# A streaming hybrid block: the first stage cut into halves of 256 tokens, and the up projections taken in pairs

**Trace summary.** How to read it: one execution, slowest core, us unless ns; L and a number is a source line. 1 busy time by engine, 2 the same in 40 slices (tenths; PEclk the granted TensorE clock), 3 DMA queues, 4 the chain that set the end, 5 groups by cost and what they waited for, 6 DMA issues and landing times.

```text
span 403.4 us, 10827 instructions; the slowest of 8 cores (398.2 to 403.4 us)
## 1 busy us (share of the span) xinstructions
PE 380.7 (94%) x4578; PEld 280.9 (70%) x4578; DVE 215.1 (53%) x537; ACT 177.1 (44%) x364; POOL 134.9 (33%) x154
## 2 busy tenths in 40 slices
PE   1999999999999899999999889999999999999995
PEld 1867787788965467767688678676766777676773
DVE  0396989976879538666495322112321665665201
ACT  3664588689675442484805444062113110111021
POOL 1173677888335230028556967100000000000000
PEclk9999999999999899999999999999999999999999
DMA  7997613132003232379343997999999999999101
GB/s 194 303 311 236 246 66 104 53 106 71 36 2 108 70 115 84 106 253 317 117 149 102 280 376 269 300 338 309 333 341 338 323 329 329 341 333 343 63 3 39
DMA packets 23995, 82.08 MB, mean 203 GB/s; under 512 B 3270, under 2 KB 4326, under 8 KB 23820
## 3 DMA queue, kind: packets, MB, share of 16 engines
q1 hardware_dynamic: 22950, 78.56, 59.1%
q0 software_dynamic: 784, 2.82, 1.9%
q10 hardware_dynamic: 214, 0.03, 0.0%
HBM read 78.50 MB, written 2.89 MB: 202 GB/s over the span
## 4 chain that ended last, share of the span: by engine, by line
PE 75%; DVE 12%; ACT 6%; issue 4%; DMA 1%; POOL 1%; ACTq 0%; DVEq 0%
PE pg L840 58%; PE pm L840 12%; PE pg L960 2%; ACT L1844 1%; DMA t_kvT<-in_x_dram 1%; ACT t_tmp L1844 1%; POOL t_WL L2261 1%; DVE t_XL L1324 1%; ACT t_WH L1844 1%; PE pm L1147 1%; DVE t_tmp L1573 1%; DVE pg L1380 1%; DVE t_past L1311 1%; DVE t_xbT L1784 1%; DVE t_hE L1755 1%
## 5 line engine op out<-in xcount | busy, mean ns | idle before, releaser
L2261 POOL TENSOR_TENSOR t_WL<-t_raw,t_WH 128x512 fp32r<-128x512 f32 (+1 forms) x30 | 55.8, 1877 | 39.5 <-ACT t_WH L1844 39.2
L840 PE MATMUL pg<-t_more_raw,t_xw 128*32 128x128 f32 (+1 forms) x1056 | 62.2, 311 | 0.0
L840 PEld LDWEIGHTS pg<-t_more_raw,t_xw 128*32 128x32 f32 (+1 forms) x1056 | 42.4, 119 | 15.8 <-issue 5.2
L840 PE MATMUL pg<-t_XH,t_WH 128*128 128x512 f32 (+1 forms) x120 | 49.5, 412 | 1.0 <-DVE t_XL L1324 0.8
L840 PE MATMUL pg<-t_WH,t_XH 128*128 128x512 f32 x128 | 45.2, 413 | 3.8 <-DVE t_Kn L1334 1.7
L840 PE MATMUL pg<-t_XL,t_WH 128*128 128x512 f32 (+1 forms) x120 | 46.8, 390 | 0.0
L2430 POOL TENSOR_TENSOR t_yrow<-t_x_pk,t_w_final 128x384 f32<-128x384 f32 x1 | 1.0, 998 | 129.8 <-ACT t_yrow L1844 129.8
L840 PE MATMUL pg<-t_XH,t_WL 128*128 128x512 f32 x112 | 43.7, 390 | 0.0
L1844 ACT ACT_TABLE_LOAD x27 | 34.6, 1283 | 1.7 <-PEq L2557 1.3
L840 PEld LDWEIGHTS pg<-t_WH,t_XH 128*128 128x128 f32 x128 | 24.1, 188 | 10.3 <-issue 2.1
L840 PE MATMUL pg<-t_raw,t_XO 128*80 128x512 f32 (+1 forms) x64 | 29.6, 563 | 0.0
(11 more groups left out here) (328 smaller groups left out, 702.0 us busy)
## 6 DMA issues: line engine op xcount, KB each, us to landing
t_more_raw<-in_weights_dram SPq DMA_DIRECT2D x86, 512.0 KB, 14.1
t_raw<-in_weights_dram SPq DMA_DIRECT2D x48, 512.0 KB, 4.7
t_kvT<-in_x_dram SPq DMA_DIRECT2D x4, 512.0 KB, 8.8
t_tmp<-in_mem_prompt_dram SPq DMA_DIRECT2D x1, 1024.0 KB, 11.1
t_memT<-in_mem_cols_dram SPq DMA_DIRECT2D x1, 1024.0 KB, 13.5
t_Kn<-in_cache_mem_k_dram SPq DMA_DIRECT2D x1, 1024.0 KB, 6.5
t_Vn<-in_cache_mem_v_dram SPq DMA_DIRECT2D x1, 1024.0 KB, 7.3
out_dram<-t_Kn POOLq DMA_DIRECT2D x1, 1024.0 KB, 12.2
```

The lines of the kernel that those rows point to most:

```text
L840: return pe.matmul(out, lhsT, rhs, start=start, stop=stop, skip_group_check=within)
L2261: q = pool.tensor_tensor(low_of(n)[:, m], buffer(n)[:, m], high_of(n)[:, m].bitcast(F32), ALU.subtract)
```

**Old kernel.**

| | us |
|---|---|
| profiled execution, its own time | 405.3 |
| its span, slowest core | 403.4 (cores 398.2 to 403.4) |
| TensorE matmul busy | 380.7 (94%) |
| VectorE, ScalarE, GpSimd busy | 215.1, 177.1, 134.9 |
| TensorE busy in 0 to 5, 5 to 10, 20 to 25 | 0.00, 1.86, 4.27 |
| TensorE busy in each 10 us from 310 to 390 | 10.0 |
| start of one group's transposes to the next's in the up stage | 5.97 (329.12 to 335.09) |
| granted TensorE clock of the stretches looked at | 1.00 |

**Computes.**

```python
def rmsnorm(x, w):
    xf = x.astype(jnp.float32)
    y = xf * lax.rsqrt(jnp.mean(xf * xf, axis=-1, keepdims=True) + RMS_EPS)
    return (y * w.astype(jnp.float32)).astype(x.dtype)
...
    proj = h @ w_in
    a_qkv, a_z, a_b, a_a, b_x, b_gate, c_q, c_f, c_i, c_g = jnp.split(proj, splits, axis=-1)
    # a_*: gated delta rule; b_*: RG-LRU; c_*: HGRN2; then
    out = jnp.concatenate([o_a, y_b, o_c], axis=-1) @ w_out
...
def layer(l, x, mem_k, mem_v, a_conv, a_s, b_conv, b_h, c_s, f_conv):
    # mixing_block, x + mix
    # memory_cross_attention: softmax over 256 memory rows, 4 heads
    # conv_ffn: (silu(gate) * val) @ w_down, where [gate, val] = conv(h @ w_up) + b, D_FF = 2816
```

**Change tried.** The first stage is done for tokens 0 to 255 and then for 256 to 511. VectorE scales the tile itself (two halves of 512 columns) in place of making a diagonal, and TensorE turns it with pure transposes. High and low parts, the gates and the first b_x projection are formed at 256 columns, in the order 0, 2, 4, 6, 1, 3, 5, 7 of the contraction blocks, and two blocks share a PSUM bank, so that an odd block's high part waits for the even block's low part. The last two x tiles are asked for after the second block of weights. Both halves of a w_k or w_v result are evacuated right behind their last matmul. The up groups are taken as one, and then five pairs: the first-row matmuls of both, then the other rows of both, then the transposes of both, with four PSUM banks in turn. The last block of key transposes moves behind the first softmax.

```diff
     elif _kind in ("q", "bg_cq", "z", "c_g"):
         BANK[_g] = int(_kind in ("bg_cq", "c_g"))
         TURN_BANK[_g] = 2
+        _used = (BANK[_g],)
+    elif _kind == "up":
+        BANK[_g] = _i % 4
+        TURN_BANK[_g] = 4 + (_i + 2) % 4
+        _used = (BANK[_g],)
+    elif _kind == "down":
+        BANK[_g] = (3, 0)[_i]
...
+UP_TURNS = [(0,)] + [(i, i + 1) for i in range(1, FB, 2)]
+
+KT_BANK = (2, 3, 2, 0)
+
+K_ORDER = (0, 2, 4, 6, 1, 3, 5, 7)
...
-                got += [("part", g, n, k)] + low
-                if kind in ("w_k", "w_v") and n == LAST_SLOT[g] and k == 0:
-                    got.append(("half", g))
+                got.append(("part", g, n, k))
+                if kind in ("w_k", "w_v") and n == LAST_SLOT[g]:
+                    got.append((("half", "post")[k], g))
+                got += low
                 low = []
...
-    out += [("x", 0), ("x", 1), ("w", 0, 0, 1), ("low", 0, 0, 1), ("x", 2), ("x", 3), ("split", 0), ("split", 1), ("w", 1, 0, 1), ("low", 1, 0, 1)]
-    out += [("split", k) for k in range(2, KC)] + [("w", 2, 0, 1), ("low", 2, 0, 1), ("pasts",), ("consts", 0)]
-    out += first[:5] + got[:2] + first[5:] + [("post", 0)] + got[2:6] + [("exps",)] + got[6:] + [("own",)]
+    def opening(h):
+
+        gates, bx = ([("opening", g, h, k) for k in K_ORDER] for g in range(2))
+        high = [("split", h, k) for k in K_ORDER]
+        if h == 0:
+            high[2:2], high[6:6] = [("x", 2)], [("x", 3)]
+            return high[:3] + gates[:1] + high[3:5] + gates[1:3] + high[5:8] + gates[3:5] + bx[:2] + high[8:] + gates[5:] + bx[2:]
+        high[4:4] = [("w", 2, 0, 1), ("low", 2, 0, 1)]
+        return high[:2] + gates[:1] + high[2:4] + bx[:1] + high[4:] + [x for k in range(1, KC) for x in (gates[k], bx[k])]
+
+    out += [("x", 0), ("x", 1), ("w", 0, 0, 1), ("low", 0, 0, 1), ("w", 1, 0, 1), ("low", 1, 0, 1)]
+    out += opening(0) + opening(1) + [("pasts",), ("consts", 0)]
+    out += first[KC:] + [("post", 0), ("exps",)] + got[KC:] + [("own",)]
...
-    fill += narrow("w_k", 1) + narrow("w_v", 0) + parts("w_v", 1)
-
-    fill.append(("post", G_OF[("w_v", 1)]))
+    fill += turned("z")[1][1:] + turned("c_g")[1][1:] + wk[4:8] + [("l2", 4)] + wk[8:12] + [("l2r",)] + wk[12:17] + [("l2q",)] + wk[17:]
+    fill += parts("w_k", 1) + parts("w_v", 0) + parts("w_v", 1)
...
-            out.append(fill[f])
             now += STEP_COST.get(OUTS[fill[f][1]][0], 0.86) if fill[f][0] == "part" else 0
-            ready[fill[f]] = now + 1.5
             tiles = tiles and fill[f][0] != "part"
-            f += 1
+            evacuated = True
+            while evacuated:
+                out.append(fill[f])
+                ready[fill[f]] = now + 1.5
+                f += 1
+                evacuated = f < len(fill) and (fill[f][0] == "half" or fill[f][0] == "post" and OUTS[fill[f][1]][0] in ("w_k", "w_v"))
...
-    late = [("xt", 2, 1), ("rstd", 2)]
-    for i in range(FB):
-        got = parts("up", i)
-        n = -1 if i else 3
-        out += got[:n] + late + got[n:] + turned("up", i)[0]
-        late = turned("up", i)[1]
+    late = [("xt", 2, 1)]
+    for some in UP_TURNS:
+        tops = [x for i in some for x in two("up", i)[0]]
+        n = len(tops) if some[0] else 3
+        out += tops[:n] + late + tops[n:] if some[0] else tops[:n] + late + tops[n:6] + [("rstd", 2)] + tops[6:]
+        for i in some:
+            out += two("up", i)[1] + turned("up", i)[0]
+        late = [turned("up", i)[1][x] for x in range(2) for i in some]
...
-        def x_bank(k):
-            return bank(k) if k < 4 else pm[:, k - 4, :]
+        def x_bank(h, k):
+
+            b = bank(2 + k // 2) if h and k < 4 else pm[:, k // 2 - 2 * h, :]
+            return b[:, L // 2 * (k % 2):L // 2 * (k % 2 + 1)]
+
+        def x_half(h):
+            return slice(L // 2 * h, L // 2 * (h + 1))
...
-                for c in (2 * n, 2 * n + 1) if n < 2 else ():
+                for c in {0: (0, 1), 2: (2, 3)}.get(n, ()):
                     sp.dma_start(x_nat[:, c, :], x[c * P:(c + 1) * P, :]).then_inc(x_loaded[c], 16)
-                if n == 1:
+                if n == 3:
...
-                if kind == "up" and i >= 2:
-                    pe.wait_ge(*post_dve.at(g - 2, "val2"))
+                if kind == "up" and i >= 4:
+                    pe.wait_ge(*post_dve.at(g - 4, "val2"))
...
-                pe.wait_ge(x_loaded[c], 16)
-                pe.wait_ge(*norm_dve.at(c, "diag"))
+                h, t = c // 2, slice(c % 2 * P, c % 2 * P + P)
                 for k in range(KC):
-                    q = mm(x_bank(k)[:, c * P:(c + 1) * P], x_nat[:, c, k * P:(k + 1) * P], heads(NS[:])[:, c, :])
-                    if c == TILES - 1:
-                        q.then_inc(*feed_pe.did(0, f"x{k}"))
+                    if k % 4 == 0:
+                        pe.wait_ge(*norm_dve.at(c, f"half{k // 4}"))
+                    if c == 2 and k == 4:
+                        pe.wait_ge(*feed_dve.at(0, "lo3"))
+                    q = pe.transpose(x_bank(h, k)[:, t], x_nat[:, c, k * P:(k + 1) * P], ident[:])
+                    if c % 2:
+                        q.then_inc(*feed_pe.did(h, f"x{k}"))
+
+            def opening(g, h, k):
+
+                t, first, last = x_half(h), k == K_ORDER[0], k == K_ORDER[-1]
+                if first:
+                    pe.wait_ge(*low_ready(g))
+                if g == 0:
+                    pe.wait_ge(*feed_dve.at(h, f"lo{k}"))
+                    both = gate_parts(None)[:, k]
+                    mm(bank(BANK[0])[0:16, t], both.rearrange("p x n -> p (x n)"), XH[:, k, t], first, False)
+                    q = mm(bank(BANK[0])[0:8, t], both[:, 0, :], XL[:, k, t], False, last)
+                else:
+                    wh, wl = (by_k(w, "b_x")[:, k, :] for w in (high_of(1), low_of(1)))
+                    mm(bank(BANK[1])[:, t], wh, XH[:, k, t], first, False)
+                    mm(bank(BANK[1])[:, t], wh, XL[:, k, t], False, False)
+                    q = mm(bank(BANK[1])[:, t], wl, XH[:, k, t], False, last)
+                if h and last:
+                    q.then_inc(slot_done, 1)
...
-                if j >= 2:
-                    pe.wait_ge(*kt_act.at(j - 2, "t"))
+                if j == 2:
+                    pe.wait_ge(*kt_act.at(0, "t"))
+                if j == 3:
+                    pe.wait_ge(*at_act.at(0, "exp1"))
...
-                v.tensor_scalar(heads(NS[:])[:, c, :], ident[:], rstd_tok[:, c:c + 1], None, ALU.mult).then_inc(*norm_dve.did(c, "diag"))
-
-            def split(k):
-                v.wait_ge(*feed_act.at(0, f"hi{k}"))
-                v.scalar_tensor_tensor(XL[:, k, :], x_bank(k), col("mix", k), XH[:, k, :].bitcast(F32), ALU.mult,
-                                       ALU.subtract).then_inc(*feed_dve.did(0, f"lo{k}"))
+                for i in range(2):
+                    half = x_nat[:, c, i * WIDE:(i + 1) * WIDE]
+                    v.tensor_scalar(half, half, rstd_tok[:, c:c + 1], None, ALU.mult).then_inc(*norm_dve.did(c, f"half{i}"))
+
+            def split(h, k):
+                v.wait_ge(*feed_act.at(h, f"hi{k}"))
+                t = x_half(h)
+                v.scalar_tensor_tensor(XL[:, k, t], x_bank(h, k), col("mix", k), XH[:, k, t].bitcast(F32), ALU.mult,
+                                       ALU.subtract).then_inc(*feed_dve.did(h, f"lo{k}"))
...
-            def split(k):
-                act.wait_ge(*feed_pe.at(0, f"x{k}"))
+            def split(h, k):
+                act.wait_ge(*feed_pe.at(h, f"x{k | 1}"))
+                if k % 2:
+                    act.wait_ge(*feed_dve.at(h, f"lo{k - 1}"))
                 act.wait_ge(mix_loaded, 16)
-                f(XH[:, k, :], x_bank(k), ACT.Identity, scale=col("mix", k)).then_inc(*feed_act.did(0, f"hi{k}"))
+                f(XH[:, k, x_half(h)], x_bank(h, k), ACT.Identity, scale=col("mix", k)).then_inc(*feed_act.did(h, f"hi{k}"))
```

More of the change, by code:

```diff
@@ L328, in schedule @@
     fill += turned("z")[0] + cg[:4] + turned("z")[1][:1] + cg[4:] + turned("c_g")[0] + wk[:2] + turned("c_g")[1][:1] + wk[2:4] + take[1] + take[2]
-    fill += turned("z")[1][1:] + turned("c_g")[1][1:] + wk[4:8] + [("l2", 4)] + wk[8:12] + [("l2r",)] + wk[12:17] + [("l2q",)] + wk[17:] + [("post", G_OF[("w_k", 0)])]
-    fill += narrow("w_k", 1) + narrow("w_v", 0) + parts("w_v", 1)
-    fill.append(("post", G_OF[("w_v", 1)]))
+    fill += turned("z")[1][1:] + turned("c_g")[1][1:] + wk[4:8] + [("l2", 4)] + wk[8:12] + [("l2r",)] + wk[12:17] + [("l2q",)] + wk[17:]
+    fill += parts("w_k", 1) + parts("w_v", 0) + parts("w_v", 1)
     wo = parts("w_out", 0)
@@ L368, in schedule @@
     c, d = cut(parts("w_q", 0), 2)
-    out += [("res", 1, 0)] + a + [("xt", 1, 0)] + b + [("kt", 0), ("kt", 1), ("res", 1, 1)] + c + [("xt", 1, 1), ("kt", 2), ("kt", 3)]
+    out += [("res", 1, 0)] + a + [("xt", 1, 0)] + b + [("kt", 0), ("kt", 1), ("res", 1, 1)] + c + [("xt", 1, 1), ("kt", 2)]
```

(31 more changed lines are left out.)

**Estimate beforehand.** TensorE was taken to bound the kernel from about 22 us on. From 402.5 us, 1.5 lost in the first stage, 2 saved in the memory projections and 0.7 in the up stage gave about 401.5 us, range 397.0 to 406.0.

**Effect.** The kernel now needs 1.0% more time.

The changed kernel took 407.72 us (median; 405.29 to 408.35) where the kernel before, beside it, took 402.71 us (402.39 to 404.78). The ratio is 1.0102, with a 95% interval of 1.0067 to 1.0137: slower by about 4 us by that ratio, and by 5 us between the medians. The forecast was 401.5 us, in 397.0 to 406.0. In some executions the cores of one die show a lower granted clock and take longer; a ratio with an interval leaves these out, while the four ratios without one (in the experiments) are of medians over executions that nearly all were of this kind, so they hint at a direction and decide nothing.

The account below looks back on a forecast made before the run.

Parts of the forecast that it names:

- about 1.5 us lost: First stage: VectorE's added work delays the third tile's transposes to about 20 us; products end at 30 to 32, before 29.4.
- strongest way to a slower end: First stage: TensorE still at slow pace when dense products begin, adding about 3 us; evacuations give nothing: 407 us.
- The price of the order: First stage, VectorE: third tile's low part stands behind the fourth tile's scaling, estimated at 1.4 us a tile.
- the convolutions of the last pair just fit: End of the up stage: the last pair's convolutions just fit; no time was put in the sum for them.
- Prompt evacuations: Memory projections: TensorE waits 3.2 us for evacuations of keys and values; prompt evacuation should give back about 2 us.
- The up stage: Three transposes cost 0.47 us for an estimated 0.33 of work; five fewer changes of shape give about 0.7 us.
- The sum: Whole kernel: 402.5 + 1.5 - 2 - 0.7, about 401.5 us.

**Why the prediction was wrong.**

The prediction was 401.5 us; the kernel took 407.72, slower by 1.0% (0.7 to 1.4). The step that failed is the last pair of up groups: the prediction held that its convolutions on VectorE just fit behind TensorE's work and put nothing for them in the sum, and they cost 2.9 to 4.5 us.

**Main cause.** Two waits of TensorE, and the half-speed passes that follow a wait, took back more than the change saved. In the down stage TensorE waits 2.36 us on every core for the last product of the last up pair, and on five of eight cores the passes behind it run at about half speed for a while: the stage is longer by 2.9 us on three cores and by 4.4 to 4.5 on five, 4.4 in the median. In the first stage the passes run at half speed until 19 to 23 us, which makes it 2.0 us longer. Savings of 4.6 us stand against it (0.5 ahead of the memory projections, 1.6 in them, 0.4 at the scores, 2.1 in the up stage). In the median of the cores TensorE's last instruction came 1.1 us later. The slowest core, which sets the time, ended 3 us later: it lost another 4.2 us between the query projection (w_q) and the output projection of the attention (w_o), in a wait of 2.16 us that ends just behind a fetch of instructions, and in slow passes after it. With other passes put into the down wait, on another chip, that stage fell from 35.0 to 36.6 us to 33.0 to 33.6, and the kernel's ratio was 1.005 (1.0015 to 1.0083); with useless matmuls in the first stage's waits besides, it was 0.998, a median without an interval.

**First stage: "about 1.5 us lost" was right in size and wrong in its reason.** The prediction saw that the third tile's transposes wait for a low part behind the fourth tile's scaling, put the end of that wait at about 20 us, and the products' end at 30 to 32 us. On the slowest core the wait ends at 17.8, and the products at 31.1 all the same. For it had the slow passes only in its strongest way to a slower end, at 3 us. They are the loss: with 30 useless passes in the waits the stage was as short as the old one (30.5 us to the first gate transposes, old 30.4, changed 32.4), with the order on VectorE unchanged. The price of the order was overrated, partly because scaling a tile took 0.88 us in the trace and not 1.4. That way to a slower end came to 407 us, close to the measured time, but by luck: it had the evacuations give nothing, and they gave 1.6 us, and it had no loss in the down stage. The granted clock of the slowest core was 0.64 in 15 to 20 us and 0.68 in 20 to 25, stretches in which it stood partly at 1.2 and partly at 2.4 GHz; in the kernel before it was 1.00 there, and the passes were fast from about 11 to 14 us on. The Trainium skill, "TensorE: Matmul & The Clock Gate", Part 1, has the clock fall to half when TensorE is idle and rise when it is busy; the traces agree, 0.21 us against 0.12 for the same product. Its Part 4 says that transposes in transpose mode do not count as busy in the same way. The trace of the slowest core speaks against a strict reading of it: after 16 such transposes in a row (9.23 to 12.88 us) the granted clock rose to full at 12.99 us, and the next four followed each other at 0.11 us; it fell again at 16.41 us, within a wait of 2.58 us. On two other cores as long a row raised nothing, and there, as on the rest, the clock rose only at 19 to 23 us. So the waits took the speed away on the slowest core; whether the short transposes delay it on the others, no run separates, for the useless passes were both real matmuls and a filling.

**Down stage: "the convolutions of the last pair just fit" is the step that failed.** They took 7.8 us from the pair's transposes (363.3 to 371.2), and TensorE had 5.4 us of passes for them. The prediction gave no sum for this step. The first down projection does have other passes that need nothing of the last pair, those of the other rows of its first eight weight blocks (3.7 us), but it ran them after all its blocks. Moving them in front of block nine removed the wait: the stage went from 35.0 to 36.6 us to 33.0 to 33.6, with the pairs kept. Splitting the last pair brought exactly the old 32.1 us, but the up stage before it took about 2 us more, 1.1 of them a new wait for ScalarE, and the ratio was 1.0051 (1.0030 to 1.0073).

**Savings.** Prompt evacuations were put at 2 us and gave 1.6: the two waits for them (1.7 and 1.5 us) are gone, but TensorE now waits 0.6, 0.7 and 0.6 us at other places of that stage, where it had one wait of 0.7. The up stage was put at 0.7 us and gave 2.1. About 0.5 of that is a shorter wait ahead of the passes that add up the squares for the norm (0.65 us before, 0.16 after), which the prediction left out. The rest is what the pairs gave: where the trace lets a pair be compared with two single groups it takes 0.45 us less, against 0.14 forecast. What of it is the change of shape, no run isolates. The 0.4 us at the attention scores was not foreseen; there a wait of 0.44 us for ScalarE's evacuation is gone.

**The slowest of eight cores.** The sum was made on one core and taken for the time. Two cores lost another 1.9 and 4.2 us between w_q and w_o, in waits of 1.34 and 2.16 us, the second followed by a granted clock of 0.83. The kernel before has such waits too, at another place (2.02 us at 130.6 us on its slowest core, where two cores took 152.3 us for a stage of 149.4). Kernels with both main losses removed still had them. They wait for no semaphore, and all 43 of over 0.6 us in the eight traces end 1.18 to 1.54 us after the end of a 16 KB packet of the instruction queue, so TensorE most likely stands still until its next instructions have come. No run moved such a fetch, and why it is late on some cores is open. How much is theirs can be estimated from the stages. TensorE's last instruction ends at 402.4 us on the slowest core after and at 399.4 before. Without the 4.2 and 1.9 us the last core after would end at 398.3, and without the 2.9 us on two cores the last before at 396.6. So some 1.7 of the 3.0 us are what the two main losses cost beyond the savings, and some 1.3 us come from these waits.

**What is left.** The ratios with one loss removed (1.005 in three kernels, 1.007 with useless matmuls alone) and of the changed kernel (1.010) come from two chips, and where they have intervals these overlap at their ends; the stage times are the firmer proof. With both losses removed one kernel stood at 1.003 and the other at 0.998, where the savings would allow 1% to be gained. Two things stand against it in the traces. On cores 0 to 3 of that chip, always the slowest ones, the up stage of these two kernels took 82.9 to 84.5 us where the changed kernel had 79.4, at a granted clock of 0.94 to 0.95. And on the other cores waits of up to 1.4 us behind fetches of instructions came up at new places. What each is worth was not tested.

**What to carry to other kernels.**

When work is taken in larger groups to save changes of shape, look at the end of the series: the last group's chain on another engine grows with the group, and something independent must be left for TensorE to do meanwhile. Price a wait of TensorE at its length and the slow passes behind it: here 2.36 us of wait cost 2.9 us on some cores and 4.5 on others. And when TensorE's work in an early stage is made smaller, ask whether it still runs fast when the dense work begins; the saved passes can be dearer than done ones.

**What the runs showed of the hardware.**

- The same wait of 2.36 us was followed by slow passes on five cores and not on three, in one execution. On core 5 the granted clock was 0.90 and lower in the stretches behind it, on core 6 it stayed at 1.00.
- Thirty useless passes in the waits made a stage 1.9 us shorter (32.4 to 30.5 us, on two chips; with the old first stage put back it was 30.7 on the second).
- On the slowest core sixteen pure transposes of four-byte data in a row (3.65 us) were followed by the full granted clock, and the next ones ran at 0.11 us in place of 0.21. On two other cores as long a row was not followed by it.
- VectorE scaled 128x512 in SBUF in 0.49 us (the second of a tile starting 0.40 us after the first) where 128x128 had taken 0.29, so the estimate of 1.4 us for two was too high. The Trainium skill, "VectorE: DVE Perf Modes", Mode 2×_2P, says that an operation with one tensor in SBUF can give two results a cycle; the durations agree, as 384 more elements a partition added only 0.20 us.
- TensorE stood still for 0.6 to 2.2 us at some places without a semaphore or a named releaser, in both kernels, longer on some cores than on others. Every such wait ended 1.2 to 1.5 us after the end of a 16 KB packet of the instruction queue.
